# Causal mask on VectorE and products with V spread over the attention slots, in a two-layer hybrid trunk

### Which function is being tuned?

```python
p_s = masked_softmax(jnp.einsum("bqgrd,bgqkd->bgrqk", q_r, k_g) * scale, smask)
o_s = jnp.einsum("bgrqk,bgqkd->bqgrd", p_s.astype(v_g.dtype), v_g)
...
wmask = (dist >= 0) & (dist < WINDOW) & (kpos_w >= 0)[None, :]
p_w = masked_softmax(jnp.einsum("bqgrd,bkgd->bgrqk", q_r, kb) * scale, wmask)
o_w = jnp.einsum("bgrqk,bkgd->bqgrd", p_w.astype(vb.dtype), vb)
return (gt[..., 0:1] * o_c + gt[..., 1:2] * o_s + gt[..., 2:3] * o_w).astype(q.dtype)
```

### Which lines change?

The mask products of TensorE go; the last score product of a slot now signals the end of the scores. VectorE adds the mask to the scores in PSUM before it takes the maxima, and in slots of two tiles it takes them by two reductions over the columns that are read later. The products with V of one slot become one call, and the calls stand at slots as two, one, one, one, one, none in every six; the semaphore counts 24 a layer instead of 8.

```diff
-LAG_TRANSPOSE, LAG_PV = 3, 6
+LAG_TRANSPOSE = 3
+DVE_MASK_SLOT = 0
...
-                                             start=part == 0 and i != 1, stop=False, skip_group_check=True)
+                                             start=part == 0 and i != 1, stop=part == 2 and k >= DVE_MASK_SLOT,
+                                             skip_group_check=True)
+                if k >= DVE_MASK_SLOT:
+                    mm.then_inc(S["score"], 1)
                 if k % 6 == 5 and k >= 11:
                     cmp_pv((k - 11) // 6)
+                if k >= DVE_MASK_SLOT:
+                    return
...
-            def pv(v):
+            def pv(k):
+                v, s = divmod(k, 3)
                 p, br = divmod(v, 2)
-                if v == 0:
+                if k == 0:
                     pe.wait_ge(*S.at("cadd", 4, l))
-                elif br == 0:
+                elif k % 6 == 0:
                     pe.wait_ge(*S.at("mix_lo", p, l))
-                for s in range(3):
-                    k = 3 * v + s
-                    pe.wait_ge(*S.at("pTd", k + 1, l))
-                    pe.wait_ge(*S.at("pTa", k + 1, l))
...
+                pe.wait_ge(*S.at("pTd", k + 1, l))
+                pe.wait_ge(*S.at("pTa", k + 1, l))
...
+            def pv_at(k):
+                if k == N_SLOTS + 3:
+                    return 21, 22, 23
+                if k < 6 or k == N_SLOTS + 2:
+                    return ()
+                return ((k - 6, k - 5), (k - 5,), (k - 5,), (k - 5,), (k - 5,), ())[k % 6]
...
-                if k >= LAG_PV and k % 3 == 0:
-                    pv(k // 3 - 2)
+                for q in pv_at(k):
+                    pv(q)
...
-                    act.wait_ge(*S.at("pv", k // 3 - 1, l))
+                    act.wait_ge(*S.at("pv", k - 5, l))
...
-                    act.wait_ge(*S.at("pv", 7, l))
+                    act.wait_ge(*S.at("pv", 21, l))
...
             def maximum(k):
                 s, b0, col = k % 3, bank_of(k), att_at(k)
                 dve.wait_ge(*S.at("score", k + 1, l))
+                if k >= DVE_MASK_SLOT:
+                    if s == 0:
+                        v = ps[:, b0:b0 + 2, :].rearrange("p a (i c) -> p a i c", c=P)[:, :, 0:4:3, :]
+                        m = negm[:, 0:P].rearrange("p (a i c) -> p a i c", a=1, i=1).broadcast_to([P, 2, 2, P])
+                    else:
+                        v = ps[:, b0:b0 + 2, (s + 1) * P:(s + 2) * P]
+                        m = negm[:, 0:P].rearrange("p (a c) -> p a c", a=1).broadcast_to([P, 2, P])
+                    chain(V.tensor_tensor(v, v, m, ALU.add))
+                if s == 0 and k >= DVE_MASK_SLOT:
+                    V.tensor_reduce(att[:, 0, col:col + 4:2], ps[:, b0:b0 + 2, 0:P], AX, ALU.max, negate=True)
+                    V.tensor_reduce(att[:, 0, col + 1:col + 4:2], ps[:, b0:b0 + 2, 256:512], AX, ALU.max, negate=True
+                                    ).then_inc(S["nmax"], 1)
+                    return
```

More of the change, by code:

```diff
@@ L63 @@
     "norm_gains": 16, "ffn_gains": 16, "oS": 4, "rb": 1, "rbps": 1, "rstd0": 1, "rstd1": 1, "rbt": 1, "rbtps": 1, "rb2": 1, "unscaled": 2, "og": 4, "ogT": 2, "ored": 1, "oroot": 1, "osq": 1, "pTa": 24, "pTd": 24,
-    "params": 160, "pscaled": 48, "ptr": 48, "pv": 8, "qdec": 1, "qhi": 4, "qkmask": 1, "qkn": 1, "qlo": 4, "qn": 4,
+    "params": 160, "pscaled": 48, "ptr": 48, "pv": 24, "qdec": 1, "qhi": 4, "qkmask": 1, "qkn": 1, "qlo": 4, "qn": 4,
     "qnT": 4, "qnps": 4, "qps": 4, "qred": 4, "qrms": 1, "qseed": 1, "qsq": 4, "roped": 1, "scan": 1, "score": 24,
@@ L930, in scores @@
                             rows = slice(a * HEAD, (a + 1) * HEAD)
-                            nc.tensor.matmul(ps[:, b0 + a, c0:c0 + n],
+                            mm = nc.tensor.matmul(ps[:, b0 + a, c0:c0 + n],
                                              hhi[rows, (p, 4 + p, p)[part], i * P:(i + 1) * P],
                                              hlo[rows, (br, br, 2 + br)[part], 0:n],
-                                             start=part == 0 and i != 1, stop=False, skip_group_check=True)
+                                             start=part == 0 and i != 1, stop=part == 2 and k >= DVE_MASK_SLOT,
+                                             skip_group_check=True)
+                if k >= DVE_MASK_SLOT:
+                    mm.then_inc(S["score"], 1)
                 if k % 6 == 5 and k >= 11:
                     cmp_pv((k - 11) // 6)
+                if k >= DVE_MASK_SLOT:
+                    return
                 for i in tiles_of(s):
@@ L958, in p_transpose @@
                     mm.then_inc(S["ptr"], 1)
-            def pv(v):
+            def pv(k):
+                v, s = divmod(k, 3)
                 p, br = divmod(v, 2)
-                if v == 0:
+                if k == 0:
                     pe.wait_ge(*S.at("cadd", 4, l))
-                elif br == 0:
+                elif k % 6 == 0:
                     pe.wait_ge(*S.at("mix_lo", p, l))
-                for s in range(3):
-                    k = 3 * v + s
-                    pe.wait_ge(*S.at("pTd", k + 1, l))
-                    pe.wait_ge(*S.at("pTa", k + 1, l))
[L970 to L976, removed]
-                mm.then_inc(S["pv"], 1)
+                pe.wait_ge(*S.at("pTd", k + 1, l))
+                pe.wait_ge(*S.at("pTa", k + 1, l))
+                pieces = ((0, 0, 2, 0), (1, 1, 1, 2)) if s == 0 else tuple((s + 1, j, 1, j) for j in range(s + 2))
+                for i, j, n, b in pieces:
+                    for g in range(NG):
+                        rows, v0 = slice(g * HEAD, (g + 1) * HEAD), br * 256 + P + g * HEAD
+                        mm = nc.tensor.matmul(ps[rows, 6, i * P:(i + n) * P], kv[:, j, v0:v0 + HEAD],
+                                              pT_of(k, g)[:, b * P:(b + n) * P],
+                                              start=br == 0 and i == 0 and j == 0, stop=False, skip_group_check=True)
+                mm.then_inc(S["pv"], 1)
+            def pv_at(k):
[4 more added lines that the diff above has]
+                return ((k - 6, k - 5), (k - 5,), (k - 5,), (k - 5,), (k - 5,), ())[k % 6]
             def cmp_pv(p):
@@ L2037, in evacuate @@
                 if k >= 6:
-                    dve.wait_ge(*S.at("pv", k // 3 - 1, l))
+                    dve.wait_ge(*S.at("pv", k - 5, l))
                 V.tensor_copy(pT_of(k, 0), ps[:, 4, 0:width(k % 3)]).then_inc(S["pTd"], 1)
```

### What did one profiled run look like?

How to read it: one execution, slowest core, us unless ns; L and a number is a source line. 1 busy time by engine, 2 the same in 40 slices (tenths; PEclk the granted TensorE clock), 3 DMA queues, 4 the chain that set the end, 5 groups by cost and what they waited for, 6 DMA issues and landing times.

```text
span 1371.9 us, 19145 instructions
## 1 busy us (share of the span) xinstructions
PE 1361.3 (99%) x7952; PEld 1147.5 (84%) x7952; DVE 616.5 (45%) x1006; ACT 507.4 (37%) x873; POOL 618.9 (45%) x334
## 2 busy tenths in 40 slices
PE   8999999999999999999999999999999999999999
PEld 7998987788888888888879999887888888888887
DVE  6638577723344213442165395766234442144421
ACT  5564336634322122222346442456342231132210
POOL 4467317643444344443344663266444444344442
PEclk9999999999999999999999999999999999999999
DMA  7326200124332243333222442010323322433222
GB/s 183 105 73 141 80 8 1 32 63 100 92 92 92 85 115 92 92 101 107 85 92 66 114 125 62 1 31 4 87 67 110 105 85 85 120 95 92 92 85 85
DMA packets 178582, 114.70 MB, mean 84 GB/s; under 512 B 46144, under 2 KB 161088, under 8 KB 178496
## 3 DMA queue, kind: packets, MB, share of 16 engines
q1 hardware_dynamic: 176384, 113.22, 29.0%
q10 hardware_dynamic: 2112, 0.26, 0.1%
HBM read 109.80 MB, written 3.67 MB: 83 GB/s over the span
## 4 chain that ended last, share of the span: by engine, by line
PE 94%; DVE 3%; POOL 1%; issue 1%; DMA 0%; ACT 0%; SPq 0%; DVEq 0%
PE ps L667 71%; PE ps L1030 6%; PE ps L779 2%; PE ps L974 2%; PE ps L957 2%; PE ps L931 2%; DVE att L2028 1%; PE ps L705 1%; PE ps L983 1%; POOL arena L1604 1%; PE ps L759 1%; PE ps L892 1%; PE ps L609 1%; PE ps L810 0%; DMA x_tok<-in_x 0%
## 5 line engine op out<-in xcount | busy, mean ns | idle before, releaser
L1525 POOL TENSOR_TENSOR w_lo<-w_raw,w_hi 128x2048 fp32r<-128x2048 f32 (+3 forms) x97 | 439.1, 4527 | 595.2 <-ACT w_hi L1185 547.4
L1185 ACT ACTIVATE w_hi<-w_raw 128x2048 fp32r<-128x2048 f32 (+3 forms) x99 | 186.7, 1885 | 557.4 <-PE ps L667 519.9
L667 PE MATMUL ps<-hT_hi,w_lo 128*128 128x512 f32 x928 | 231.2, 391 | 0.0
L667 PE MATMUL ps<-hT_hi,w_hi 128*128 128x512 f32 x896 | 224.3, 392 | 0.0
L667 PE MATMUL ps<-hT_lo,w_hi 128*128 128x512 f32 x896 | 222.7, 390 | 0.0
L667 PEld LDWEIGHTS ps<-hT_hi,w_lo 128*128 128x128 f32 x928 | 173.3, 188 | 35.8 <-issue 0.3
L667 PEld LDWEIGHTS ps<-hT_lo,w_hi 128*128 128x128 f32 x896 | 167.7, 188 | 35.0 <-issue 0.3
L667 PEld LDWEIGHTS ps<-hT_hi,w_hi 128*128 128x128 f32 x896 | 166.7, 188 | 34.3 <-issue 0.4
L2080 DVE TENSOR_TENSOR aT_lo<-ffn_tmp,aT_hi 128x512 fp32r<-128x512 f32 x44 | 142.1, 3229 | 30.7 <-ACT aT_hi L1195 30.7
L2143 DVE TENSOR_TENSOR ffn_tmp<-ps,ffn_tmp 128x512 f32<-128x512 f32 x44 | 30.4, 692 | 243.7 <-ACT ffn_tmp L1486 243.7
L2152 DVE SCALAR_TENSOR_TENSOR x_tok<-ps,st,x_tok 128x512 f32<-128x512 f32 x32 | 24.0, 750 | 175.4 <-PE ps L667 175.4
(11 more groups left out here) (326 smaller groups left out, 1811.3 us busy)
## 6 DMA issues: line engine op xcount, KB each, us to landing
w_raw<-in_w_gate_up SPq DMA_DIRECT2D x88, 512.0 KB, 5.0
w_raw<-in_w_in SPq DMA_DIRECT2D x19, 1024.0 KB, 5.2
w_raw<-in_w_down SPq DMA_DIRECT2D x16, 1024.0 KB, 5.0
w_raw<-in_w_down SPq DMA_DIRECT2D x8, 768.0 KB, 4.4
w_raw<-in_w_out SPq DMA_DIRECT2D x16, 256.0 KB, 3.8
w_raw<-in_w_out SPq DMA_DIRECT2D x8, 512.0 KB, 4.7
w_raw<-in_w_in SPq DMA_DIRECT2D x2, 1120.0 KB, 5.4
w_raw<-in_w_in SPq DMA_DIRECT2D x2, 1056.0 KB, 7.1
```

The lines of the kernel that those rows point to most:

```text
L667: mm = nc.tensor.matmul(out_ap, a(ab, k), b(bb, k), start=first and i == 0, stop=last and i == len(kts) - 1)
L1185: nc.scalar.activation(whi[:, c % 2, 0:kt * w], raw[:, c % 2, 0:kt * w], ACT.Copy).then_inc(S["w_hi"], 1)
L1525: nc.gpsimd.tensor_tensor(wlo[:, c % 2, 0:kt * w], raw[:, c % 2, 0:kt * w], whi[:, c % 2, 0:kt * w].bitcast(F32), ALU.subtract).then_inc(S ...
```

### How long did it take before?

| | |
|---|---|
| median of three runs | 1373.88 us (1373.64 to 1375.7) |
| the profiled execution, its own time | 1373.7 us |
| its span in the trace | 1371.9 us |
| TensorE matmul busy | 1361.3 us (99%) |
| VectorE busy | 616.5 us (45%) |
| ScalarE busy | 507.4 us (37%) |
| GpSimd busy | 618.9 us (45%) |
| granted TensorE clock | 1.00 |

### What happened to the run time?

The edit cost 0.64% of the run time.

The median is 1382.83 us (1381.59 to 1384.23), 9.0 us more than the 1373.85 us of the kernel before beside it: a ratio of 1.0064, 95% interval 1.0051 to 1.0077. The change makes the kernel slower, and the time lies 2.8 us above the predicted range.

What follows compares the result with a forecast made beforehand. The prediction took TensorE as the limit for most of the attention slots, with VectorE setting the pace in the first. Its terms summed to 2 x (2.3 - 3) = -1.4 us, giving 1372.5 us, range 1364 to 1380 us.

Steps and rivals of the forecast that it cites:

- the second term: Later attention slots, where TensorE and VectorE become nearly equal: about 3 us a layer was expected back.
- the first term: First attention slots, where VectorE sets the pace: additions of four or five slots lengthen the path by about 2.3 us a layer.
- TensorE loses 0.66 us of mask products per three slots: Attention slots: TensorE is freed of 0.12 us per one-tile slot and 0.42 us per two-tile slot, 10.6 us over sixteen triples.
- The spread products cost about 4 us in gaps of 0.17 us: Products with V: five blocks in six slots instead of two, each after a 0.17 us gap, give back about 4 us.
- Waits caused by the long burst of products go: Attention slots: VectorE's waits caused by the 2.2 us burst of products with V disappear; no size was given for them.
- The other side: Every attention slot: VectorE delays maxima, exp and later scores, none of TensorE's saving shows, 1379 us; slower had chance 0.30.

### Why was the prediction wrong?

The prediction summed two terms in each layer, 2.3 us lost in the first of the 24 attention slots and about 3 us won in the later ones, and came to 1372.5 us, no change that counts. Measured were 1382.83 us, 9.0 us slower. The main cause is that nothing was won in the later slots, while both parts of the change cost time: spreading the products with V alone took the kernel from 1373.9 to 1378.4 us, and moving the mask on top added 4.4 us more, all of it in slots 0 to 6. The step that failed is the second term, the gain in the later slots; the first term had the right mechanism and the wrong size.

- *TensorE loses 0.66 us of mask products per three slots, 10.6 us in all.* The two durations behind it, 0.12 us in a slot of one query tile and 0.42 us in a slot of two, are read rightly, but 0.42 us is on the high side: with the products spread and the mask on TensorE it is 0.34 us in 12 of the 16 slots of two tiles, which would make 9.3 us in all. The worth is less again. With the mask on no engine and the products spread the kernel took 1371.9 us, 6.5 us less than with the mask on TensorE (1378.4 us), and a part of that may come from VectorE's maxima, which were also 0.2 us shorter in 16 slots. TensorE comes to the transposes of the probabilities earlier and waits there for GpSimd's scaling: 4.4 us in the first layer without any mask, 0.3 us with TensorE's. These waits suggest that the three slots between scores and transposes were already about as long as the way through VectorE, ScalarE and GpSimd. The prediction put what TensorE saves after the price of the spreading at 6.5 us; it was 2.0 us, from 1373.9 us before to 1371.9 us with the products spread and no mask on any engine.

- *The spread products cost about 4 us in gaps of 0.17 us.* The size is near the 4.5 us measured, in part by luck, as the reason holds for half at most. Putting the products of slot 17 one slot earlier, ahead of the transposes of the delta rule's output, which wait for GpSimd, brought the kernel with spread products from 1378.4 to 1376.2 us. That wait ends 10.2 to 10.3 us after VectorE starts the last step of the delta rule's normalisation, however early TensorE arrives; work moved behind it is paid in full (1.09 us of products a layer, 2.2 us back in two layers). The gaps fit what is left, though no run takes them by themselves: at slot 12, with five blocks done in place of two, the scores start 0.55 us late, and three further gaps of 0.17 us are 0.51 us. That the gaps are the whole price is refuted: products in pairs, with 11 blocks a layer in place of 18, took 1380.8 us.

- *In the first slots, where VectorE sets the pace, the additions lengthen the path by about 2.3 us a layer.* The mechanism was right, the term too large, and a second one was missing. With VectorE adding in slots 0 to 6 alone, products as before, the scores were 1.33 us late from slot 7 to slot 23. The longer work on VectorE also leaves TensorE idle, and in some layers its clock then falls to half: some 1.7 us more in the layer where that was seen. This kernel took 1377.9 us in the median, and 1376.2 and 1376.8 us in its two executions at a mean clock of 1.000; the kernel before took 1374.3 us beside it.

- *In the later slots about 3 us a layer come back.* This step failed. The kernel in which VectorE adds from slot 7 on, products spread, took 1378.40 us, and the one with TensorE adding everywhere, products spread, 1378.39 us: the additions and TensorE's saving cancel, and the price of the spreading stays, so that the later slots lost 2.2 us a layer in place of winning 3. TensorE's transposes of the probabilities then wait 5.2 us for GpSimd in the first layer, against 0.3 us with TensorE's mask. The prediction had itself put VectorE at about 19 of 20 us in this stretch, and in the changed kernel it was 19.07 us; so full an engine left little room, and still the sum took nearly all of TensorE's 6.5 us as a gain. From slot 18 on the end of the stage hangs on VectorE's normalisation and the 10.2 to 10.3 us behind it, so that TensorE's time between them buys nothing.

- *Waits caused by the long burst of products go.* They do shrink: with the mask on VectorE, its waits for the scores in the first layer are 7.0 us with the products bunched (the longest 2.8 us) and 3.6 us with them spread (the longest 1.3 us). Moving the mask costs 8.3 us with the products bunched and 4.4 us with them spread. But the 3.9 us between them do not even pay for the 4.5 us that the spreading costs.

- *The other side: VectorE delays every slot, nothing of TensorE's saving shows, 1379 us.* This was nearer to what happened: in slots 7 to 23 nothing of the saving showed. It left out the price of the spread products and the clock.

What is counted, by differences that add up to the 9.0 us by construction: 4.5 us for spreading; 3.2 us for the additions where the clock stayed up, as the one execution of the changed kernel with a mean clock of 1.000 took 1381.59 us against the 1378.39 us of spreading alone; and 1.2 us from there to the median, whose executions have a mean clock of 0.999. With TensorE's mask back in slots 0 to 6 the last two were gone. The 3.2 us are more than the 2 x 1.33 us that the additions of the first slots cost with the products bunched. In the second layer of the changed kernel, where the clock held, the scores start later than with spreading alone by 1.34 us at slot 7, 1.74 us at slot 8 and 1.88 us at slot 23, so the rest arises just behind the first slots; why stays open. The fall of the clock cost less here than the 1.7 us of the other kernel: at slot 23 the first layer, where it fell, is 0.87 us further behind the kernel before than the second.

### What carries over to other kernels?

Work taken from an engine that looks full is worth only what the next wait behind it leaves: look for the engine that delivers to it (here GpSimd, three slots later) and at how much slack there is, before adding up durations. When work is spread or moved, find the waits whose end does not depend on the engine, and keep the work ahead of them. In a stage where several engines are nearly equal, read stretch by stretch which one has no gap, and put nothing on that one.

### What did the runs show of the hardware?

TensorE's granted clock fell from full to half speed (2.4 to 1.2 GHz) after a stretch in which VectorE kept it waiting. The wait stands ahead of the transposes of one slot, which may start when VectorE has copied those of the slot before out of PSUM; first the kernel before, then the changed kernel in its first and its second layer:

```profile
214.03 1.03 PE L957 MATMUL ps<-ident,pbuf 128*128 128x128 f32 x6 [0.69 <-DVE idle_w L2039]
```

```profile
215.50 1.51 PE L963 MATMUL ps<-ident,pbuf 128*128 128x128 f32 x6 [1.69 <-DVE idle_w L2064]
...
899.33 1.16 PE L963 MATMUL ps<-ident,pbuf 128*128 128x128 f32 x6 [1.69 <-DVE idle_w L2064]
```

The stretches around the first of these gaps in the changed kernel, with the columns of the earlier trace rows:

```profile
214.00:216.00 2.00, 0.49 (x3) 0.31 (x3) 2.00 (x4) 1.26 (x4) 1.13 (x2) 0.94 0.00 0
216.00:218.00 2.00, 2.00 (x10) 1.18 (x11) 1.90 (x6) 0.67 (x2) 0.94 (x2) 0.50 0.00 0
218.00:220.00 2.00, 2.00 (x22) 1.82 (x18) 1.35 (x4) 1.15 (x5) 1.90 (x2) 0.71 0.03 8
```

TensorE was busy for 0.49 of 2 us, and the clock was 0.50 in the next 2 us. The same place in the second layer of the same execution kept the full clock, with TensorE busy for 0.65 of 2 us:

```profile
897.00:899.00 2.00, 0.65 (x12) 0.44 (x8) 1.97 (x4) 0.91 (x2) 0.86 (x3) 1.00 0.00 0
```

The Trainium skill, in "TensorE: Matmul & The Clock Gate", section "Part 1: The HAM clock gate", says that a monitor of how busy the array has been sets its clock. The fall behind the idle stretch agrees. The rows also show that two equal gaps of 1.69 us can end differently; the kernel with VectorE adding in slots 0 to 6 alone has times in groups some 1.5 us apart, by their mean clock. A change that adds an idle stretch of TensorE pays for it twice in some executions.
